# Attention with queries and keys split in the third sweep, operands of 128+128+33 rows, and output gates two tiles ahead

## The chip, the cores and the metric

The kernel runs on one core of a Trainium2 chip. The metric is the device time of one execution in microseconds (us). The change touches five places of one program, so its effect is the sum of several.

## What is computed

The reference is two layers (`DEPTH` 2) of a trunk whose mixer has four parallel branches over one input projection. The 2048 latent tokens and 128 context tokens make 17 tiles of 128. Only the attention branches and the output concern us:

```python
q_a = mla_queries(...)   # 4 heads, 96 wide: RMS norm, gain, rotation of the last 32
k_a, v_a = mla_keys(...) # 4 heads, values 64 wide
q_d, k_d, v_d            # 4 query heads, 2 key heads, 64 wide
s = jnp.einsum('bqgrd,bkgd->bgrqk', qblk, k) * scale
p = jax.nn.softmax(s, axis=-1)
o = jnp.einsum('bgrqk,bkgd->bqgrd', p, v)
out = jnp.concatenate([o_a, o_b, o_c, o_d], axis=-1) @ w_out[l]
x = x + gate * out
```

Latent tokens attend to 128 cached keys and the 2048 latent keys (2176, or 17 tiles of 128); context tokens attend to context alone. We call the 96-wide heads MLA and the 64-wide ones GQA. Exact products are made of parts: an operand a is split into a high part (a rounded copy in the type `fp32r`, which TensorE takes) and a low part (a minus the high part), and a product is high x high + high x low + low x high.

## The kernel before

Each layer runs phase after phase: channels (first sweep over the tiles), gates (second sweep), heads (third sweep), cache, scan, attention and output. The engines are programmed one by one, in written order, and wait for each other by semaphores.

**Third sweep (`heads_phase`).** Per tile of 128 tokens TensorE (PE) projects the tile (`bD`, `bE`; 48 matmuls), DVE takes means and norms (`means`, `latents`), PE makes queries and keys (`bU`, `bK`), DVE normalises and rotates them (`heads`, whose last instruction writes `GR`, L1139), and PE transposes them into PSUM (`bQ`, `bR`: eight transposes of 96 rows; `bG`: three). ACT copies the three results to `QST`, `KST`, `GST` (L1055 to L1060), and then the value projection `bK` to `KV` (L1049). SP's queue stores the copies to `scratch_QT` and `scratch_KT` (L940 to L948), then the values from `KV` (L951). ACT's copies wait until the stores of the tile before have landed, and its copy to `KV` until the values' store has. The work is pipelined: DVE runs `means(n)`, `latents(n)`, `heads(n-1)`.

**Attention (`attention_phase`).** Each of eight heads is two blocks of 1024 queries, a block is 17 units (key tiles u). A unit's scores for 1024 queries go to one of two PSUM tiles `ST` in two halves of 512 columns; ACT turns them into probabilities `Pb` (L2110), DVE adds those up, and PE multiplies by the values (`pv`, L1992). Between them stand the fills (L1917, L1923) of the next block: products of high parts, whose row maxima DVE takes (L2131) and PE turns into a row (`max_row`); the negated maximum is one more row of the operands. In an MLA unit each half is three products of 97 rows:

```python
pe.matmul(out, K1[par][0:RM, ks], Q1[par][0:RM, qs], start=True, stop=False)
pe.matmul(out, K1[par][0:RM, ks], Q2[par][:, qs], start=False, stop=False)
mm = pe.matmul(out, K2[par][:, ks], Q1[par][0:RM, qs], start=False, stop=True)
```

In a GQA unit each half is two products, of 128 and 65 rows. PE takes units in pairs: scores, scores, fill, values of two units, fill. A head's queries and keys are loaded raw by SP (`kraw`, `qraw`) and split while the head before is worked on: `hi` on ACT (L2068, L2071), `lo` on DVE (L2145, L2149), in the first block of a head. At the phase's start PE waits for these loads and for eight memsets on POOL, and then runs the 17 fills of block 0 with no scores between them, each waiting for the reduction of the one before, since all use the PSUM tile `p1`.

**Output (`output_phase`).** Per tile PE transposes the gated branches (`turn`, L2320), ACT copies the high part (`oTh`), DVE subtracts (`low`, L2418), PE multiplies by `w_out` (48 matmuls, L2332 to L2334), DVE scales the result (`Y`, L2434) and POOL adds `X` (L2458). DVE's order is `gates(n+1)`, `low(n+1)`, `Y(n)`: the gates of a tile stand right ahead of its use.

## Time and profile before

| what | value |
|---|---|
| three runs, us | 4556.88, 4564.6, 4570.74 (median 4564.6) |
| profiled execution, us | 4557.84 |
| its span, us | 4556.1, 54296 instructions |
| PE busy | 3877.5 us (85%), 18734 matmuls |
| DVE busy | 3036.5 us (67%) |
| ACT busy | 1430.7 us (31%) |
| POOL busy | 311.7 us (7%) |
| mean granted TensorE clock | 0.894 of full speed |

PE is busy for most of the span; the other engines' busy time matters only where PE waits for them. A stretch with a granted clock under 1 has matmuls at the lower of the two speeds for a part of it.

### The profile page before, as it was taken

What the parts mean: (1) busy time and instruction counts of PE and PEld (TensorE: products, weight loads), DVE (VectorE), ACT (ScalarE), POOL (GpSimd) and SP (SyncE); (2) the same over time, 40 slices, a digit from 0 to 9 for tenths busy, and PEclk for the clock granted to TensorE, in tenths of its full rate; (3) what the DMA queues carried; (4) which work ended last, traced back from release to release, by engine and by line L of the source; (5) the groups of instructions that cost most, each with busy time, mean ns of one, the idle gap of its engine ahead of it and who ended that gap; (6) DMA issues with size and microseconds to landing.
All of it is one profiled execution on the core that took longest, in us unless ns stands there. A gap on an engine that the chain in (4) does not pass through costs nothing. (4 is left out here: it accounts for less than half of the span.)

```text
span 4556.1 us, 54296 instructions
## 1 busy us (share of the span) xinstructions
PE 3877.5 (85%) x18734; PEld 2767.3 (61%) x18734; DVE 3036.5 (67%) x5294; ACT 1430.7 (31%) x2566; POOL 311.7 (7%) x319
## 2 busy tenths in 40 slices
PE   5898979578599999987869897984868999999688
PEld 1897767355456555545759886773545656555366
DVE  1556957467477788856645397674756777888475
ACT  0651123211234444431136211331113444444311
POOL 0000000012100000001210000000220000000022
PEclk8899989767699999998989998995768999999799
DMA  7545445222201111114345353542220101110343
GB/s 289 192 142 154 148 139 143 73 77 60 52 18 27 32 29 29 32 35 170 134 141 187 123 179 119 143 124 73 66 61 22 25 24 38 40 30 11 110 141 117
DMA packets 338139, 427.17 MB, mean 94 GB/s; under 512 B 136808, under 2 KB 276456, under 8 KB 323328
## 3 DMA queue, kind: packets, MB, share of 16 engines
q1 hardware_dynamic: 328128, 353.01, 25.4%
q0 software_dynamic: 9792, 71.31, 5.0%
q8 instruction: 130, 2.13, 0.2%
q14 instruction: 89, 0.73, 0.1%
HBM read 279.84 MB, written 144.37 MB: 93 GB/s over the span
## 5 line engine op out<-in xcount | busy, mean ns | idle before, releaser
L2131 DVE TENSOR_REDUCE attn_mx<-attn_p 128x1 f32<-128x1024 f32 x512 | 625.4, 1222 | 299.1 <-PE attn_p L1923 298.2
L2110 ACT ACTIVATE attn_Pb<-attn_ST 128x1024 f32<-128x1024 f32 x544 | 549.8, 1026 | 860.9 <-PE attn_ST L1980 493.9
L2172 DVE TENSOR_TENSOR attn_acc<-attn_acc,attn_Pb 128x1024 f32<-128x1024 f32 x480 | 584.0, 1217 | 28.4 <-ACT attn_Pb L2110 26.4
L1992 PE MATMUL attn_OT<-attn_Pb,attn_V 128*64 128x512 f32 x2176 | 563.1, 633 | 0.0
L1923 PE MATMUL attn_p<-attn_K,attn_Q 96*128 96x512 f32 (+1 forms) x1024 | 370.7, 444 | 58.2 <-DVE attn_mx L2131 55.4
L1923 PEld LDWEIGHTS attn_p<-attn_K,attn_Q 96*128 96x128 f32 (+1 forms) x1024 | 172.7, 196 | 300.7 <-DVE attn_mx L2131 257.3
L522 PE MATMUL chan_b<-chan_hh,w_in_hi 128*128 128x256 f32 (+1 forms) x1152 | 328.7, 285 | 1.2 <-DVE w_in_lo L381 1.1
L523 PE MATMUL chan_b<-chan_hh,w_in_lo 128*128 128x256 f32 (+1 forms) x1152 | 325.8, 283 | 0.0
L524 PE MATMUL chan_b<-chan_hl,w_in_hi 128*128 128x256 f32 (+1 forms) x1152 | 325.8, 283 | 0.0
L841 DVE SCALAR_TENSOR_TENSOR gate_GY<-gate_win,gate_fw,gate_GY 128x1096 f32<-128x1096 f32 x240 | 311.7, 1370 | 0.4
L1992 PEld LDWEIGHTS attn_OT<-attn_Pb,attn_V 128*64 128x64 f32 x2176 | 132.3, 140 | 249.9 <-issue 207.6
L2332 PE MATMUL out_pY<-out_wh,out_oTh 128*128 128x512 f32 x544 | 227.8, 419 | 24.1 <-issue 24.1
L804 PE MATMUL gate_b<-w_in_hi,gate_ht 128*128 128x512 f32 x544 | 214.1, 394 | 35.3 <-DMA gate_ht<-scratch_HT 35.3
L522 PEld LDWEIGHTS chan_b<-chan_hh,w_in_hi 128*128 128x128 f32 x1152 | 222.2, 193 | 1.6 <-DVE w_in_lo L381 1.6
L523 PEld LDWEIGHTS chan_b<-chan_hh,w_in_lo 128*128 128x128 f32 x1152 | 222.2, 193 | 0.0
L524 PEld LDWEIGHTS chan_b<-chan_hl,w_in_hi 128*128 128x128 f32 x1152 | 222.0, 193 | 0.0
L2334 PE MATMUL out_pY<-out_wh,out_oTl 128*128 128x512 f32 x544 | 221.6, 407 | 0.0
L2333 PE MATMUL out_pY<-out_wl,out_oTh 128*128 128x512 f32 x544 | 221.1, 406 | 0.0
L1982 PE MATMUL attn_ST<-attn_Q,attn_K 128*128 128x512 f32 x544 | 217.8, 400 | 0.2
L1978 PE MATMUL attn_ST<-attn_Q,attn_K 97*128 97x512 f32 x544 | 216.8, 399 | 0.0
L1979 PE MATMUL attn_ST<-attn_Q,attn_K 97*128 97x512 f32 x544 | 215.4, 396 | 0.0
L1983 PE MATMUL attn_ST<-attn_Q,attn_K 65*128 65x512 f32 x544 | 215.4, 396 | 0.0
(337 smaller groups left out, 7330.7 us busy)
## 6 DMA issues: line engine op xcount, KB each, us to landing
gate_ht<-scratch_HT POOLq DMA_DIRECT2D x34, 1024.0 KB, 6.2
head_ht<-scratch_HT POOLq DMA_DIRECT2D x34, 1024.0 KB, 5.8
mod_w<-in_w_mod SPq DMA_DIRECT2D x16, 1536.0 KB, 12.5
...
```

The lines of the kernel that those rows point to most:

```text
L522: pe.matmul(dst, hi[:, c, cols], H, start=(c == 0), stop=False)
L523: pe.matmul(dst, lo[:, c, cols], H, start=False, stop=False)
L524: mm = pe.matmul(dst, hi[:, c, cols], L, start=False, stop=(c == DC - 1))
L841: ins = dve.scalar_tensor_tensor(y, win[i][:, f, k:k + WIN], fw[:, f, k:k + 1], y, ALU.mult, ALU.add)
L1923: mm = pe.matmul(p1[:, c * 512:(c + 1) * 512], Q1[par][0:rows, q0:q0 + P], K1[par][0:rows, k0:k0 + 512], start=True, stop=True)
L1992: mm = pe.matmul(OT[o * HD:(o + 1) * HD, :], V[par][:, kt, :], Pb[unit % NPB][:, o * 512:(o + 1) * 512], start=(kt == 0), stop=(kt == NKT ...
L2110: act.activation(Pb[unit % NPB][:, :], ST[unit % 2][:, :], ACT.Exp).then_inc(q["exp_done"], 1)
L2131: ins = dve.tensor_reduce(mx[:, t, w:w + 1], p1[:, :], AX.X, ALU.max)
L2172: ins = dve.tensor_tensor(sums[:, :], sums[:, :], prob[:, :], ALU.add)
L2332: pe.matmul(pY[par][:, cols], oTh[par][:, c, :], wh[:, c, cols], start=(c == 0), stop=False)
L2333: pe.matmul(pY[par][:, cols], oTh[par][:, c, :], wl[:, c, cols], start=False, stop=False)
L2334: mm = pe.matmul(pY[par][:, cols], oTl[par][:, c, :], wh[:, c, cols], start=False, stop=(c == DC - 1))
```

## The change

1. Third sweep: `QST`, `KST`, `GST` hold a high and a low part. ACT still copies the high parts; DVE subtracts the low ones from the same PSUM tiles (`lows`, three instructions per tile, behind `heads`). PE's next transposes, which overwrite those PSUM tiles, wait for the low parts. SP stores both parts to `QM`, `KM`, `QG`, `KG` (twice the bytes; four GQA stores in place of six). `cache_phase` does the same for the cached keys, with two subtractions.
2. `modulation_phase`: the stores of zeros to the GQA heads' unused rows are gone.
3. Attention: `hi` and `lo` are gone. POOL's queue loads each head's parts straight into the operands: `K1` and `Q1` of 128 rows (96 of high x high, 32 of high x low), `K2` and `Q2` of 128 rows (the other 64 of high x low, 64 of low x high), `K3` and `Q3` of 33 rows (the last 32 of low x high, and the maximum), the 33 at rows 0 to 32 for the first half of the queries and again at rows 64 to 96 for the second. GQA fills are row pairs too: one half of the keys at rows 0 to 63, the other at rows 64 to 127. The fills of block 0 alternate between `p1` and `ST[1]`. Context queries and keys come by 20 loads and four additions on POOL. MLA maxima and their row copies are two instructions each.
4. Output: `gates(n+2)` stand ahead of `low(n+1)` and `Y(n)`; `gates(1)` ahead of `low(0)`; the addition of `X` moves from POOL to DVE; `turn(n+1)` stands in the first half of the product instead of the second, the convolution's transposes at its start.

```diff
-            for h in range(4, NH):
-                sp.dma_start(S.QT[h, HD:QK, :], zeros[:, 0:NT * P]).then_inc(stored, 16)
-                sp.dma_start(S.KT[h, HD:QK, :], zeros[:, :]).then_inc(stored, 16)
...
-                    sp.dma_start(S.KT[0:4, :, key].rearrange("h r t -> r h t"), KST[:, :, :]).then_inc(q["k_stored"], 16)
-                    sp.wait_ge(q["gst_ready"], m + 1 + START)
+                    sp.wait_ge(q["qlow_ready"], m + 1 + START)
+                    sp.dma_start(S.QM[:, :, :, tok].rearrange("s h r t -> r (s h) t"),
+                                 QST[:, :, :, :].rearrange("r s h t -> r (s h) t").bitcast(F32)).then_inc(q["q_stored"], 16)
+                    sp.wait_ge(q["klow_ready"], m + 1 + START)
+                    sp.dma_start(S.KM[:, :, :, key].rearrange("s h r t -> r (s h) t"),
+                                 KST[:, :, :, :].rearrange("r s h t -> r (s h) t").bitcast(F32)).then_inc(q["k_stored"], 16)
+                    sp.wait_ge(q["glow_ready"], m + 1 + START)
                     for o in range(2):
                         part = slice(o * HD, (o + 1) * HD)
-                        sp.dma_start(S.QT[4 + o:NH:2, 0:HD, tok].rearrange("h r t -> r h t"), GST[part, 0:2, :]).then_inc(q["g_stored"], 16)
-                        for h in (4 + 2 * o, 5 + 2 * o):
-                            sp.dma_start(S.KT[h, 0:HD, key], GST[part, 2, :]).then_inc(q["g_stored"], 16)
+                        sp.dma_start(S.QG[o, :, :, :, tok].rearrange("k s r t -> r (k s) t"),
+                                     GST[part, 0:2, :, :].rearrange("r k s t -> r (k s) t").bitcast(F32)).then_inc(q["g_stored"], 16)
+                        sp.dma_start(S.KG[o, :, :, key].rearrange("s r t -> r s t"),
+                                     GST[part, 2, :, :].bitcast(F32)).then_inc(q["g_stored"], 16)
                 if 1 <= n <= NT:
                     sp.wait_ge(q["sq_ready"], n + START)
                     sp.dma_start(S.V[0:4, :, n, :].rearrange("h p d -> p h d"), KV[:, :, NOPE:P]).then_inc(q["v_stored"], 16)
...
                     pe.wait_ge(q["qkr_ready"], n - 1 + START)
-                    pe.wait_ge(q["kst_ready"], n - 2 + START)
+                    pe.wait_ge(q["klow_ready"], n - 2 + START)
...
                     pe.wait_ge(q["gr_ready"], n - 1 + START)
-                    pe.wait_ge(q["gst_ready"], n - 2 + START)
+                    pe.wait_ge(q["glow_ready"], n - 2 + START)
...
+            def lows(m):
+
+                dve.wait_ge(q["qst_ready"], m + 1 + START)
+                dve.tensor_tensor(QST[:, 1, :, :], bQ[0:QK, :].rearrange("p (h t) -> p h t", h=4), QST[:, 0, :, :].bitcast(F32),
+                                  ALU.subtract).then_inc(q["qlow_ready"], 1)
+                dve.wait_ge(q["kst_ready"], m + 1 + START)
+                dve.tensor_tensor(KST[:, 1, :, :], bR[0:QK, :].rearrange("p (h t) -> p h t", h=4), KST[:, 0, :, :].bitcast(F32),
+                                  ALU.subtract).then_inc(q["klow_ready"], 1)
+                dve.wait_ge(q["gst_ready"], m + 1 + START)
+                dve.tensor_tensor(GST[:, :, 1, :], bG[:, 0:3 * P].rearrange("p (k t) -> p k t", k=3), GST[:, :, 0, :].bitcast(F32),
+                                  ALU.subtract).then_inc(q["glow_ready"], 1)
...
+            for n in range(NT + 2):
+                if n <= NT:
+                    means(n)
                 if n < NT:
                     latents(n)
-                if n:
+                if 1 <= n <= NT:
                     heads(n - 1)
+                if n >= 2:
+                    lows(n - 2)
...
+            def load(h):
+
+                par, (a, b) = h % 2, K.qk_loaded[h % 2]
+                if is_mla(h):
+                    khi, klo, qhi, qlo = S.KM[0, h], S.KM[1, h], S.QM[0, h], S.QM[1, h]
+                    keys, toks = slice(0, KEYS), slice(0, LAT)
+                    pool.dma_start(K1[par][0:QK, :], khi[:, keys]).then_inc(a, 16)
+                    pool.dma_start(Q1[par][0:QK, :], qhi[:, toks]).then_inc(a, 16)
+                    pool.dma_start(K1[par][QK:P, :], khi[0:R3, keys]).then_inc(a, 16)
+                    pool.dma_start(Q1[par][QK:P, :], qlo[0:R3, toks]).then_inc(a, 16)
+                    pool.dma_start(K2[par][0:HD, :], khi[R3:QK, keys]).then_inc(b, 16)
+                    pool.dma_start(Q2[par][0:HD, :], qlo[R3:QK, toks]).then_inc(b, 16)
+                    pool.dma_start(K2[par][HD:P, :], klo[0:HD, keys]).then_inc(b, 16)
+                    pool.dma_start(Q2[par][HD:P, :], qhi[0:HD, toks]).then_inc(b, 16)
...
+                        pool.dma_start(K3[par][rows, :], klo[HD:QK, keys]).then_inc(b, 16)
+                        pool.dma_start(Q3[par][rows, :, :], qhi[HD:QK, toks].rearrange("r (b o t) -> r b o t", b=PER, o=2)[:, :, half, :]).then_inc(b, 16)
+                else:
+                    o, pair = h % 2, (h - NMLA) // 2
+                    khi, klo, qhi, qlo = S.KG[pair, 0], S.KG[pair, 1], S.QG[o, pair, 0], S.QG[o, pair, 1]
...
+            load(0)
+            zero, summed, ones = Chain(pool, q["zeroed"]), Chain(pool, q["c_summed"]), Chain(pool, q["ones"])
+            zero(pool.memset(mtm[:, :, :], 0.0))
...
-
-                pool.wait_ge(q["st_done"], (NMLA - 1 + i) * PER * NKT + START)
-                ones(pool.memset(K2[i][HD:RG, :].bitcast(F32), 1.0))
+                for at in (R3, QK):
+                    ones(pool.memset(K3[i][at:at + 1, :].bitcast(F32), 1.0))
+            load(1)
+            for h in range(2, NH):
+                pool.wait_ge(q["st_done"], (h - 1) * PER * NKT + START)
+                if h in (NMLA, NMLA + 1):
+                    zero(pool.memset(K2[h % 2][0:HD, :].bitcast(F32), 0.0))
+                    pool.memset(K2[h % 2][0:1, :].bitcast(F32), 1.0).then_inc(q["ones_set"], 1)
+                load(h)
 
...
+                if B == 0:
+                    out = (p1, ST[1])[r % 2]
+                    if r >= 2:
+                        pe.wait_ge(q["red_done"], r - 1 + START)
+                else:
+                    out = p1
                     pe.wait_ge(q["red_done"], B * NKT + r + START)
                 if r == 0:
...
                     t, w = divmod(r - 1, WIDE)
                     q0 = b * QB + t * P
                     for c in range(2):
                         k0 = w * 1024 + c * 512
-                        mm = pe.matmul(p1[:, c * 512:(c + 1) * 512], Q1[par][0:rows, q0:q0 + P], K1[par][0:rows, k0:k0 + 512], start=True, stop=True)
+                        if is_mla(h):
+                            qt, kt = Q1[par][0:QK, q0:q0 + P], K1[par][0:QK, k0:k0 + 512]
+                        elif c == 0:
+                            qt, kt = Q1[par][0:HD, q0:q0 + P], K1[par][0:HD, k0:k0 + 512]
+                        else:
+                            qt, kt = Q2[par][HD:P, q0:q0 + P], K1[par][HD:P, k0:k0 + 512]
+                        mm = pe.matmul(out[:, c * 512:(c + 1) * 512], qt, kt, start=True, stop=True)
                 mm.then_inc(q["p1_done"], 1)
...
                     out = ST[unit % 2][:, half * 512:(half + 1) * 512]
                     qs = slice(b * QB + half * 512, b * QB + half * 512 + 512)
-                    if is_mla(h):
-                        pe.matmul(out, K1[par][0:RM, ks], Q1[par][0:RM, qs], start=True, stop=False)
-                        pe.matmul(out, K1[par][0:RM, ks], Q2[par][:, qs], start=False, stop=False)
-                        mm = pe.matmul(out, K2[par][:, ks], Q1[par][0:RM, qs], start=False, stop=True)
-                    else:
-                        pe.matmul(out, K1[par][:, ks], Q1[par][:, qs], start=True, stop=False)
-                        mm = pe.matmul(out, K2[par][0:RG, ks], Q2[par][0:RG, qs], start=False, stop=True)
+                    pe.matmul(out, K1[par][:, ks], Q1[par][:, qs], start=True, stop=False)
+                    mm = pe.matmul(out, K2[par][:, ks], Q2[par][:, qs], start=False, stop=not is_mla(h))
+                if is_mla(h):
+                    for half in range(2):
+                        out, rows = ST[unit % 2][:, half * 512:(half + 1) * 512], slice(half * HD, half * HD + R3 + 1)
+                        mm = pe.matmul(out, K3[par][rows, ks], Q3[par][rows, b, :], start=False, stop=True)
                 mm.then_inc(q["st_done"], 1)
 
...
-                if not last:
-                    gates(n + 1, 1 - par, j + par)
+            def body(n, par, j, more, ahead):
+                if ahead:
+                    gates(n + 2, par, j + 1)
+                if more:
                     low(n + 1, 1 - par)
                 dve.wait_ge(y_done, n + 1 + START)
                 dve.wait_ge(stored[par], j * 16 + START)
-                emit(dve.tensor_tensor(Y[par][:, :], pY[par][:, :], gate[:, 1 if last else 0, :], ALU.mult), tch, dve, n + 1)
+                emit(dve.tensor_tensor(Y[par][:, :], pY[par][:, :], gate[:, 0 if more else 1, :], ALU.mult), tch, dve, n + 1)
+                dve.wait_ge(x_loaded[par], j * 16 + 16 + START)
+                emit(dve.tensor_tensor(Y[par][:, :], X[par][:, :], Y[par][:, :], ALU.add), y_ready, dve, n + 1)
 
```

**DVE in the third sweep.** The end of one tile's `heads` and the start of the next tile's `means`, before:

```order
L1084 TENSOR_TENSOR head_t<-head_GN,head_rp 128x384 [waits head0_s5_done,head0_gn_ready]
L1088 TENSOR_TENSOR head_t<-head_GN,head_rp 128x12x16 x2
L1139 TENSOR_TENSOR head_GR<-head_t 128x384 [waits head0_g_steps]
L1094 TENSOR_REDUCE head_ss<-head_gsq 128x6 [waits head0_e3_ready]
L1096 TENSOR_REDUCE head_ss<-head_qsq 128x4 [waits head0_sq_ready]
```

and the same place of the changed kernel:

```order
L1083 TENSOR_TENSOR head_t<-head_GN,head_rp 128x384 [waits head0_s5_done,head0_gn_ready]
L1087 TENSOR_TENSOR head_t<-head_GN,head_rp 128x12x16 x2
L1138 TENSOR_TENSOR head_GR<-head_t 128x384 [waits head0_g_steps]
L1147 TENSOR_TENSOR head_QST<-head_bQ,head_QST 96x512 [waits head0_qst_ready]
L1150 TENSOR_TENSOR head_KST<-head_bR,head_KST 96x512 [waits head0_kst_ready]
L1153 TENSOR_TENSOR head_GST<-head_bG,head_GST 128x3x128 [waits head0_gst_ready]
L1093 TENSOR_REDUCE head_ss<-head_gsq 128x6 [waits head0_e3_ready]
L1095 TENSOR_REDUCE head_ss<-head_qsq 128x4 [waits head0_sq_ready]
```

The three subtractions stand between `GR` and the next means; they belong to the tile before the one whose `GR` they follow.

**SP's queue in the third sweep.** The stores of one tile up to the values of the next, before:

```order
L940 DMA scratch_QT<-head_QST 96x4x128 [waits head0_qst_ready]
L942 DMA scratch_KT<-head_KST 96x4x128 [waits head0_kst_ready]
L946 DMA scratch_QT<-head_GST 64x2x128 [waits head0_gst_ready]
L948 DMA scratch_KT<-head_GST 64x128 x2
L946 DMA scratch_QT<-head_GST 64x2x128
L948 DMA scratch_KT<-head_GST 64x128 x2
L951 DMA scratch_V<-head_KV 128x4x64 [waits head0_sq_ready]
```

and now:

```order
L936 DMA scratch_QM<-head_QST 96x8x128 [waits head0_qlow_ready]
L939 DMA scratch_KM<-head_KST 96x8x128 [waits head0_klow_ready]
L944 DMA scratch_QG<-head_GST 64x4x128 [waits head0_glow_ready]
L946 DMA scratch_KG<-head_GST 64x2x128
L944 DMA scratch_QG<-head_GST 64x4x128
L946 DMA scratch_KG<-head_GST 64x2x128
L950 DMA scratch_V<-head_KV 128x4x64 [waits head0_sq_ready]
```

The store of the values now stands behind stores that wait for DVE's three subtractions.

**PE in an MLA block.** A changed stretch of two units (L2034, L2035: 128 rows; L2039: the two 33-row products; L2048: values):

```order
L1978 MATMUL attn_p<-attn_K,attn_Q 128x512 x2
L2034 MATMUL attn_ST<-attn_Q,attn_K 128x512
L2035 MATMUL attn_ST<-attn_Q,attn_K 128x512
L2034 MATMUL attn_ST<-attn_Q,attn_K 128x512
L2035 MATMUL attn_ST<-attn_Q,attn_K 128x512
L2039 MATMUL attn_ST<-attn_Q,attn_K 128x512 x2
```

The five rows of scores then come once more, another fill and the values follow. Before, six products (L1978, L1979, L1980, twice) stood in place of these four and the pair.

## Rows read from the trace of the kernel before

**Rows 1.** Windows; columns: us, busy of PE, PEld, DVE, ACT, POOL, clock, DMA, GB/s.

```profile
590.00:868.00 278.00, 237.69 (x1156) 189.85 (x1156) 177.67 (x574) 89.09 (x289) 7.92 (x15) 0.94 0.47 128
1150.00:1217.00 67.00, 29.21 (x89) 19.56 (x89) 27.25 (x25) 9.04 (x22) 12.50 (x8) 0.55 0.25 58
1217.00:1650.00 433.00, 428.81 (x1860) 259.99 (x1861) 328.21 (x292) 176.90 (x223) 1.90 (x1) 0.97 0.12 29
4300.00:4550.00 250.00, 217.61 (x974) 174.86 (x974) 166.37 (x418) 29.01 (x62) 60.78 (x46) 0.96 0.36 124
```

**Rows 2.** Timeline of one tile of the third sweep: start, us, engine, line, tiles.

```profile
739.39 0.56 DVE L1139 TENSOR_TENSOR head_GR<-head_t 128x384 f32<-128x384 f32 x1
740.00 0.55 PE L1008 MATMUL head_bG<-ident,head_GR 128*128 128x128 f32 x3 [1.01 <-DVE head_GR L1139]
740.38 1.46 PE L1018 MATMUL head_bU<-head_wuq,head_LT 96*128 96x384 f32 x4
743.12 0.59 ACT L1049 ACTIVATE head_KV<-head_bK 128x512 f32<-128x512 f32 x1
744.03 0.55 DVE L1096 TENSOR_REDUCE head_ss<-head_qsq 128x4 f32<-128x384 f32 x1 [3.62 <-ACT head_ksq L1050]
754.00 0.56 DVE L1139 TENSOR_TENSOR head_GR<-head_t 128x384 f32<-128x384 f32 x1
```

**Rows 3.** Group of DVE's subtraction from PSUM in the output phase.

```profile
L2418 DVE TENSOR_TENSOR out_oTl<-out_pT,out_oTh x9: 1224/1224/1226, 4370.6 to 4492.1; 128x1024 fp32r<-128x1024 f32 x9
```

**Rows 4.** SP's queue in the same tile, and the values' landing (source L951).

```profile
745.38 0.61 SPq L946 DMA_DIRECT2D scratch_QT<-head_GST  x1
749.26 0.59 SPq L951 DMA_DIRECT2D scratch_V<-head_KV  x1
DMA to landing us min/median/max: 1.9/5.5/7.3
```

**Rows 5.** DMA view, third sweep: KB each, median us to landing.

```profile
head_ht<-scratch_HT POOLq DMA_DIRECT2D x15, 1024.0 KB, 5.8
scratch_QT<-head_QST SPq DMA_DIRECT2D x17, 192.0 KB, 2.1
```

**Rows 6.** PE's timeline in an MLA block: fill, scores of two units, fill.

```profile
1407.43 0.74 PE L1923 MATMUL attn_p<-attn_K,attn_Q 96*128 96x512 f32 x2
1408.01 0.40 PE L1978 MATMUL attn_ST<-attn_Q,attn_K 97*128 97x512 f32 x1
...
1410.75 0.63 PE L1923 MATMUL attn_p<-attn_K,attn_Q 96*128 96x512 f32 x2
```

**Rows 7.** PE's timeline in the scan: 128 rows, then 64, then 128.

```profile
1011.88 0.39 PE L1624 MATMUL fwd_pY<-fwd_xdt,fwd_L 128*128 128x64 f32 x2
1012.20 0.49 PE L1593 MATMUL fwd_pG<-fwd_X 64*128 64x128 f32 x4
1012.62 1.12 PE L1598 MATMUL fwd_pO<-scan_Sp,fwd_X 128*128 128x512 f32 x2
```

**Rows 8.** Attention of layer 0: one maximum per block; a GQA head's key subtraction.

```profile
L2137 DVE TENSOR_REDUCE attn_mtm<-attn_mx x8: 168/179/181, 1213.3 to 1598.4; 128x8 f32<-128x24 f32 x8
L2137 DVE TENSOR_REDUCE attn_mtg<-attn_mx x8: 179/179/180, 1651.0 to 1988.0; 128x8 f32<-128x24 f32 x8
L2145 DVE TENSOR_TENSOR attn_K<-attn_kraw,attn_K x6: 1287/1289/1289, 1673.7 to 1874.7; 64x1088 fp32r<-64x1088 f32 x6
```

**Rows 9.** Timeline of the attention's start in layer 0.

```profile
1165.85 1.94 PE L1917 MATMUL attn_p<-attn_K,attn_Q 96*128 96x128 f32 x8 [22.14 <-POOL attn_Q L1898]
1171.71 1.22 PE L1923 MATMUL attn_p<-attn_K,attn_Q 96*128 96x512 f32 x2 [1.32 <-DVE attn_mx L2131]
1174.25 1.22 PE L1923 MATMUL attn_p<-attn_K,attn_Q 96*128 96x512 f32 x2 [1.32 <-DVE attn_mx L2131]
1221.59 1.03 ACT L2110 ACTIVATE attn_Pb<-attn_ST 128x1024 f32<-128x1024 f32 x1 [5.04 <-PE attn_ST L1980]
```

**Rows 10.** Chain that ended last, output of layer 1: first and last transposes of 16.

```profile
4311.14 0.87 PE out_pT L2320 x8
...
4534.49 1.09 PE out_pT L2320 x8
```

**Rows 11.** SP's queue at the program's start: the first of eight stores of zeros.

```profile
63.12 0.43 SPq L243 DMA_DIRECT2D scratch_QT<-mod_zeros  x1
```

279 lines of the change are left out of this document (134 added, 145 removed).

## The prediction

> **What bounds the kernel now.** I read the page's busy shares first, then windows phase by phase, then timelines at the places that the change touches. Windows [rows 1] show four different limits. In the attention's blocks (1217 to 1650) PE is busy for 428.8 of 433.0 us and DVE for 328.2: there only PE's own instructions count. In the third sweep (590 to 868) PE is busy for 237.7 of 278.0, DVE for 177.7 and ACT for 89.1: no engine is full, a loop of waits through PE, ACT and DVE sets the pace. The attention's start (1150 to 1217) has PE busy for 29.2 of 67.0 us at a clock of 0.55. In the output (4300 to 4550) PE is busy for 217.6 of 250.0 us.
>
> **Third sweep.** One tile takes 14.61 us, from one `GR` (739.39) to the next (754.00) [rows 2]. Call G the end of `GR`, 739.95. PE's `bG` follows at once and `bU` starts at G+0.43; ACT's copy to `KV` comes at G+3.17, the means at G+4.08 [rows 2], and from there DVE runs almost unbroken to the next `GR`. So what moves the copy to `KV` or the means moves the tile. The three new subtractions stand right behind `GR`. `GR` itself costs 0.56 for 384 columns [rows 2], a subtraction from PSUM of 1024 columns 1.22 [rows 3]; on that line 512 columns cost 0.69. The low parts are then ready at G+1.38 (keys) and G+1.94 (GQA). Two chains start from there:
> - PE: its eight transposes, before the change already done when `GR` ends, now wait for the keys' low part. `bG` takes (740.38-740.00)/3 = 0.13 for each transpose [rows 2], so eight take 1.0 and `bG` 0.38: `bU` starts at G+2.8 instead of G+0.43, +2.4 us.
> - SP: four GQA stores wait for G+1.94; six issues from 745.38 to 749.26 took 0.65 each [rows 4], so the values' store behind them is issued at G+4.55. It lands at least 1.9 us later [rows 4], at G+6.45, and ACT's next copy to `KV` waits for that. Ahead of the values go 3 x 384 KB from G+0.7 on; at the rate of the 1024 KB load, 5.8 us [rows 5], they take 6.5 us and end at G+7.2. ACT's copies of the next tile's high parts, ahead of `KV` in ACT's order, wait for these same landings.
>
> I take G+6.9 for the copy to `KV`, against G+3.17: +3.7 us per tile. Ends: +2.4 (only PE's chain) and +6.9 (the values land after 5.5 us, the median [rows 4], at G+10.05). Sixteen periods and 2 us more at the end for the last tile: 61 per layer, **+122** in both (81 to 225). DVE has no cover to give: its idle time here is the wait for ACT [rows 2]. The two subtractions of the cache phase stand on its chain, 1 us per layer: **+2**.
>
> **MLA scores.** Twelve products lie between 1408.01 and 1410.75, 0.228 each [rows 6]; a unit's six take 1.37. Now it has four of 128 rows, at the same price since a product's time goes by its columns (96 and 97 rows cost the same here), 0.91, and a pair. What the pair costs no row shows directly. At best its two products run fully at once, 0.23. At worst they run one after the other, 0.46. To this comes the change between products of 128 rows and of 64. Rows of the scan have it: two products of 128 rows and 64 columns take 0.32 from 1011.88 to the first product of 64 rows at 1012.20, although four such in a row (of 64 rows) take 0.42 [rows 7], 0.105 each; so 0.11 is lost. There weights set the pace already; behind products of 512 columns, whose weights load in their shadow, a load of about 0.105 comes into the open too. In the attention's rows the fill behind the values (64 columns wide) takes 1408.01-1407.43 = 0.58 for two products of 0.228, 0.12 over [rows 6]. So a change costs 0.12 to 0.21, and there are two per unit. That makes 0.91+0.23+0.24 = 1.38 to 0.91+0.23+0.42 = 1.56, or, with products one after the other, up to 1.79. I take 1.54: the scan's rows are the only ones with that very change. +0.17 for 17 units of 8 blocks in 2 layers, 272 units: **+48** (0 to +115). Without any price for the change it is 272 x -0.23 = -62.
>
> The Trainium skill ("TensorEngine Tiling (Array Packing)", "Theoretical Speedup") gives up to twice the speed for a dimension of at most 64; by this alone the sum would get -62 in place of +48. The same page ("Key Properties") says that changing the tiling mode drains TensorE; the scan's rows agree, with 0.11 us lost.
>
> The second reduction of 0.18 [rows 8] and the second row copy stand in the chain at each of 16 MLA blocks' ends: 0.35 each, **+5**.
>
> **GQA blocks.** PE's scores stay four products per unit. A block takes (1988.0-1651.0)/7 = 48.1 us [rows 8]. The splitting of the next head goes: 4 subtractions of up to 1.29 us [rows 8] for each of three heads, 15.5 per layer on DVE. The MLA blocks had theirs hidden behind a full PE; a GQA unit has a third fewer scores, and DVE is nearer. I count half, -8 per layer (0 to -15). Fills as row pairs save 0.23 and cost two changes of 0.12 to 0.21 per pair beside the scores, near nothing, -0.05: -3 per layer. **-22** in all (+10 to -36).
>
> **The attention's start.** The first fill comes at 1165.85 after 22.1 us of idle, put down to POOL's memsets; fills then follow every 2.54 us (1171.71, 1174.25), and the first probabilities come at 1221.59 [rows 9]. With two PSUM tiles the pace is DVE's 1.2 us for 1024 columns [rows 3], so up to 17 x 1.3 = 22 us per layer go. Against this: head 0's first operands, 2.1 MB, and 1.5 MB of context parts now come in together, and at 177 KB per us [rows 5] that is 20 us, as long as the wait before; then PE's context scores, behind the fourth fill, wait for four POOL additions after the last of 20 loads. I take -12 per layer, **-24** (0 to -44).
>
> **Output.** 15 periods from 4311.14 to 4534.49 make 14.89 us each [rows 10], of which PE is busy for 217.6/250 = 0.87 [rows 1], 12.96, at a clock of 0.96; at full clock 12.4. With gates two tiles ahead PE waits for `low` alone. DVE is busy for 166.4/250 x 14.89 = 9.9 [rows 1], and with the addition of 1.2 for 11.1: under PE's, so PE sets the pace, 12.5. -2.4 in 16 periods is -38; ahead of the first product now stands one more set of gates, 9.9-2 x 1.22 = 7.4 us: -31 per layer, **-62** (-45 to -75). POOL loses its addition, and nothing waits for POOL.
>
> **Program start.** Eight issues of 0.43 us and their gaps [rows 11], ahead of the first weights: **-4**.
>
> **Sum.** 122+2+48+5-22-24-62-4 = +65. The profiled execution took 4557.8, 6.8 under the median of the three runs, and the sum is made against it: **4623 us**. A change of less than 0.3% (14 us) can't be told from none.
>
> **Rivals.**
> 1. *The pair costs one product, nothing for the change* (the other side). For it: the values' products are narrower tiles too, and cost only 0.12 per change. Against: the scan's rows. -110 on the sum: **4513**. It decides from a unit of 1.26 us downwards (-31 in all in place of +48), where the whole becomes faster by more than 14. The Trainium skill's speedup of up to twice is this rival. Chance 0.17.
> 2. *The third sweep is bound by PE's chain alone, and a change costs 0.12*: the GQA stores are four instead of six, and land in time. 65-41-45 = -21 at both, +20 and +24 with one: 4537 to 4582, most of it **4562**. Against: the values' store is queued behind `glow_ready` in any case. Chance 0.15, 0.12 of it within 0.3%.
> 3. *The values' store lands late* (5.5 us as before, behind twice the bytes), *or the pair's products run one after the other*: +103 or +67, **4690 to 4726**. For the former: the median landing before. Against: the 1024 KB load, with which they collided, is issued later. Chance 0.15.
> 4. *The output doesn't get faster*, since DVE, with addition and gates in line, is late with `low`: +62, **4685**. Against: 11.1 of 12.5 us. Chance 0.06.
>
> The forecast, 4582 to 4665, keeps 0.47. So faster 0.17, same 0.12, slower 0.71. The range from 4525 to 4700 leaves out most of rival 1 and the upper part of rival 3; the forecast's own is 4582 to 4665.
>
> **What would show it.** Third sweep: `GR` to `GR` near 18.3 us, with the copy to `KV` 6.9 after `GR`, and ACT or DVE released by a store's landing; at 17.0 PE's chain alone holds. MLA blocks near 58 us instead of (1598.4-1213.3)/7 = 55.0 [rows 8]; under 51 rival 1 holds. The first probabilities some 12 us earlier after the phase's start. Output transposes 12.5 us apart. The prediction is wrong as a whole if the third sweep keeps its 14.6 us, or if MLA blocks get shorter.

## Result and profile after

| | median us | runs |
|---|---|---|
| kernel before | 4563.35 | 4 (4556.88 to 4570.74) |
| changed kernel | 4676.36 | 4 (4667.62 to 4678.93) |

The ratio is 1.0244, with a 95% interval of 1.0223 to 1.0265: the change costs 113 us. The forecast was 4623, with a range from 4525 to 4700: the side was right, the cost came out at nearly twice the 60 us that this makes.

The profiled execution took 4675.45 us. Its page, the first lines:

```profile
span 4673.1 us, 54162 instructions
## 1 busy us (share of the span) xinstructions
PE 3919.9 (84%) x18734; PEld 2662.4 (57%) x18734; DVE 3015.0 (65%) x5386; ACT 1361.8 (29%) x2502; POOL 316.4 (7%) x435
```

PE is busy for 42 us more and waits for 75 us more. Which phase that is, the windows tell (the same columns as in [rows 1]: us, then busy of PE, PEld (its weight loads), DVE, ACT, POOL, granted clock, DMA, GB/s):

```profile
587.00:935.00 348.00, 259.79 (x1156) 206.37 (x1156) 205.63 (x626) 91.56 (x289) 9.01 (x17) 0.87 0.45 127
1227.00:1299.00 72.00, 33.75 (x103) 23.60 (x104) 23.30 (x23) 5.52 (x20) 25.69 (x33) 0.52 0.94 184
1299.00:1761.00 462.00, 456.53 (x1878) 222.57 (x1877) 314.13 (x286) 163.30 (x214) 23.62 (x36) 0.96 0.18 37
1761.00:2106.00 345.00, 342.15 (x1565) 174.69 (x1563) 289.62 (x261) 156.53 (x214) 8.46 (x17) 1.00 0.19 40
4450.00:4600.00 150.00, 143.49 (x670) 116.16 (x670) 111.53 (x311) 21.66 (x47) 17.50 (x22) 0.98 0.45 155
```

The third sweep (the first row) has the same 1156 matmuls as before [rows 1], in 348 us instead of 278; the clock fell from 0.94 to 0.87. The MLA blocks (third) are full of PE as before. In the output (fifth) PE is now busy for 0.96 of the time, before for 0.87 [rows 1].

Each phase's length, from its first to its last instruction in the two traces and summed over both layers, against the terms of the prediction:

| term | predicted | measured | lengths, before to changed, layer 0 and layer 1 |
|---|---|---|---|
| third sweep | +122 | +149 | 273.4 to 347.8, 273.1 to 348.1 |
| cache phase | +2 | +2 | 16.7 to 17.9, 16.0 to 16.9 |
| MLA blocks, their ends | +53 | +52 | 434.7 to 462.6, 434.9 to 458.5 |
| GQA blocks | -22 | -47 | 368.4 to 345.0, twice |
| attention's start | -24 | +6 | 68.8 to 71.2, 69.1 to 73.1 |
| output | -62 | -46 | 290.1 to 268.2, 289.9 to 266.0 |
| program start | -4 | +1 | first sweep starts at 109.0, then 109.7 |
| sum | +65 | +117 | spans: 4556.1 to 4673.1 |

**Third sweep.** The timeline of one tile of the changed kernel:

```profile
773.29 0.56 DVE L1138 TENSOR_TENSOR head_GR<-head_t 128x384 f32<-128x384 f32 x1
773.77 0.68 DVE L1147 TENSOR_TENSOR head_QST<-head_bQ,head_QST 96x512 fp32r<-96x512 f32 x1
775.19 0.61 PE L1002 MATMUL head_bQ<-ident,head_QKt 128*96 128x128 f32 x4 [1.62 <-DVE head_KST L1150]
776.23 1.46 SPq L946 DMA_DIRECT2D scratch_KG<-head_GST  x1
776.41 1.46 PE L1017 MATMUL head_bU<-head_wuq,head_LT 96*128 96x384 f32 x4
779.06 1.05 SPq L950 DMA_DIRECT2D scratch_V<-head_KV  x1
782.02 0.60 ACT L1048 ACTIVATE head_KV<-head_bK 128x512 f32<-128x512 f32 x1 [2.77 <-DMA scratch_V<-head_KV]
782.93 0.55 DVE L1095 TENSOR_REDUCE head_ss<-head_qsq 128x4 f32<-128x384 f32 x1 [6.96 <-ACT head_ksq L1049]
792.89 0.56 DVE L1138 TENSOR_TENSOR head_GR<-head_t 128x384 f32<-128x384 f32 x1
```

Compare with [rows 2], counting from `GR`'s end (773.85). The subtraction takes the 0.68 that was worked out. PE's transposes wait for the second one; `bU` starts at +2.56 instead of +0.43. But ACT's copy to `KV` comes at +8.2, released by the landing of the values' store, which SP issued at +5.2 behind the stores that wait for DVE. The two chains of the prediction are both there, and SP's is the later one, by more than forecast. Over the tiles of both layers the copy comes 7.3 to 8.8 us after `GR`, and a tile takes 18.9 us on average.

Two tiles of the same sweep, each from `GR` to `GR`, the second of them the one above:

```profile
637.70:657.30 19.60, 16.43 (x68) 12.75 (x68) 11.95 (x37) 5.23 (x17) 0.53 (x1) 0.83 0.46 133
773.30:792.90 19.60, 13.90 (x70) 10.90 (x68) 11.95 (x37) 6.67 (x24) 0.53 (x1) 1.00 0.48 134
```

They take the same 19.6 us at granted clocks of 0.83 and 1.00: while SP's chain is the later one, the fallen clock isn't what makes these tiles long.

**MLA blocks.** PE's timeline around the first of two row pairs:

```profile
1502.18 0.39 PE L2035 MATMUL attn_ST<-attn_Q,attn_K 128*128 128x512 f32 x1
1502.50 0.50 PE L2039 MATMUL attn_ST<-attn_Q,attn_K 33*128 33x512 f32 x2
1502.93 0.50 PE L2034 MATMUL attn_ST<-attn_Q,attn_K 128*128 128x512 f32 x1
1503.27 0.39 PE L2035 MATMUL attn_ST<-attn_Q,attn_K 128*128 128x512 f32 x1
```

Read the distances between starts, not the durations, since matmuls overlap. A product of 128 rows is followed 0.23 later by its like [rows 6]; here the last one ahead of the pair takes 0.32, the pair 0.43, the first one behind it 0.34. The pair with its two changes (a change is the step from products of 128 rows to a pair, or back) thus costs 0.09+0.43+0.11 = 0.63; the forecast had 0.23+0.42 = 0.65, from the scan.

**The attention's start.** The first fill, POOL's first addition of context parts, and PE's context scores:

```profile
1241.40 1.97 PE L1966 MATMUL attn_p<-attn_K,attn_Q 96*128 96x128 f32 x8 [22.62 <-DMA attn_Q<-scratch_QM]
...
1259.17 2.59 POOL L1930 TENSOR_TENSOR attn_cQ<-attn_cQ 96x512 f32<-96x512 f32 x2 [24.41 <-DMA attn_cK<-scratch_KG]
...
1264.48 4.08 PE L1986 MATMUL attn_ST<-attn_cK,attn_cQ 96*128 96x128 f32 x16 [17.38 <-POOL attn_cK L1930]
```

PE idles 22.6 us ahead of the first fill, as before [rows 9], now for a load; then again 17.4 us ahead of the context scores.

**Output.** What DVE waits for inside a tile's gates, and PE for behind them:

```profile
4521.30 0.15 DVE L2443 TENSOR_SCALAR out_vv<-out_vv 128x1 f32<-128x1 f32 x1 [1.60 <-ACT out_sq L2395]
...
4528.80 0.41 PE L2350 MATMUL out_pT<-ident,out_C 128*128 128x128 f32 x2 [0.83 <-DVE out_oTl L2458]
```

### The profile page after: what moved, and what is told of

The parts are those of the page before. It is cut to its first block and busy times, and to the rows that moved or that the text cites. A ratio compares the mean times of both kernels' runs of the same rounds, so it can differ in the third digit from the quotient of the medians.

```text
span 4673.1 us, 54162 instructions
## 1 busy us (share of the span) xinstructions
PE 3919.9 (84%) x18734; PEld 2662.4 (57%) x18734; DVE 3015.0 (65%) x5386; ACT 1361.8 (29%) x2502; POOL 316.4 (7%) x435
## 5 line engine op out<-in xcount | busy, mean ns | idle before, releaser
L2172 DVE TENSOR_REDUCE attn_mx<-attn_p 128x1 f32<-128x1024 f32 x496 | 607.4, 1224 | 332.5 <-PE attn_p L1978 325.5
L2048 PE MATMUL attn_OT<-attn_Pb,attn_V 128*64 128x512 f32 x2176 | 554.9, 625 | 0.0
L2034 PE MATMUL attn_ST<-attn_Q,attn_K 128*128 128x512 f32 x1088 | 464.6, 427 | 0.2
L2035 PE MATMUL attn_ST<-attn_Q,attn_K 128*128 128x512 f32 x1088 | 432.0, 397 | 0.0
L1978 PE MATMUL attn_p<-attn_K,attn_Q 64*128 64x512 f32 (+1 forms) x992 | 314.6, 484 | 14.9 <-DVE attn_mx L2172 14.1
L1978 PEld LDWEIGHTS attn_p<-attn_K,attn_Q 64*128 64x128 f32 (+1 forms) x992 | 126.0, 193 | 285.4 <-DVE attn_mx L2172 204.6
L2034 PEld LDWEIGHTS attn_ST<-attn_Q,attn_K 128*128 128x128 f32 x1088 | 207.0, 190 | 115.1 <-issue 68.2
L2048 PEld LDWEIGHTS attn_OT<-attn_Pb,attn_V 128*64 128x64 f32 x2176 | 130.0, 137 | 229.1 <-issue 180.2
L2035 PEld LDWEIGHTS attn_ST<-attn_Q,attn_K 128*128 128x128 f32 x1088 | 207.6, 191 | 35.9
```

Of the source, the lines that this page charges most:

```text
L1978: mm = pe.matmul(out[:, c * 512:(c + 1) * 512], qt, kt, start=True, stop=True)
L2034: pe.matmul(out, K1[par][:, ks], Q1[par][:, qs], start=True, stop=False)
L2035: mm = pe.matmul(out, K2[par][:, ks], Q2[par][:, qs], start=False, stop=not is_mla(h))
L2048: mm = pe.matmul(OT[o * HD:(o + 1) * HD, :], V[par][:, kt, :], Pb[unit % NPB][:, o * 512:(o + 1) * 512], start=(kt == 0), stop=(kt == NKT ...
L2172: ins = dve.tensor_reduce(mx[:, t, w:w + 1], made[:, :], AX.X, ALU.max)
```

## Experiments

All are the changed kernel with the edit shown, unless said otherwise. Times are medians; behind each stands its ratio to the kernel before, with the 95% interval. The phases follow each other, so a block or a tile is read in the trace by itself.

**1. The values' store first.**

```diff
+                if 1 <= n <= NT:
+                    sp.wait_ge(q["sq_ready"], n + START)
+                    sp.dma_start(S.V[0:4, :, n, :]...).then_inc(q["v_stored"], 16)
                 if n >= 2:
                     m = n - 2
...
-                if 1 <= n <= NT:
-                    sp.wait_ge(q["sq_ready"], n + START)
-                    sp.dma_start(S.V[0:4, :, n, :]...).then_inc(q["v_stored"], 16)
```

> The changed kernel with one edit: in the third sweep SP issues the store of the values (from KV) ahead of the stores of queries and keys instead of behind them. In the changed kernel a tile takes 19.4 us and ACT's copy to KV comes 8.2 us after GR's end, released by the landing of the values' store. Theory A (two chains, the later one is SP's: the store waits behind six issues that wait for DVE's subtractions): the copy then follows PE's chain alone, at 5.4 us after GR, the tile takes 16.7 us, the third sweep 348 - 16 x 2.7 = 305 us, the whole about 4676 - 86 = 4590 us. Theory B (the doubled bytes of queries and keys, 1.15 MB a tile, hold the tile up wherever the values' store stands, because ACT's copies wait for their landing too): the sweep stays above 335 us. Theory C (DVE's three subtractions themselves make the tile longer, 1.9 us): no change in the tile either, since they stay where they are.

4646.07 us, 1.0188 (1.0171 to 1.0205) of before; the sweep 333.5 us. That is 14 us of the 43 forecast. The windows of two neighbouring tiles, each from `GR` to `GR`, tell why:

```profile
731.50:748.20 16.70, 13.56 (x68) 10.91 (x68) 11.96 (x36) 5.32 (x17) 0.53 (x1) 1.00 0.56 156
748.20:767.80 19.60, 16.40 (x68) 12.72 (x68) 11.97 (x37) 5.24 (x18) 0.53 (x1) 0.83 0.46 132
```

The first takes exactly the 16.7 us of theory A; the second, with the same 68 matmuls, 19.6 at a clock of 0.83. In both PE waits some 3.2 us for DVE's subtraction. Theory A is right on the order of waits (ACT waits for PE here, no longer for a store), but leaves out the clock that PE loses: here, where PE's own chain is the later one, the lower clock does lengthen the tile, by 2.9 us.

**2. PE makes the next queries and keys first** (with edit 1):

```diff
+                if 1 <= n <= NT:
+                    pe.wait_ge(q["lt_ready"], n + START)
...
+                    pe.matmul(bK[:, :], LT[:, 2, :], wukv[:, :], start=True, stop=True).then_inc(q["s2_done"], 1)
                 if n >= 2:
                     pe.wait_ge(q["qkr_ready"], n - 1 + START)
                     pe.wait_ge(q["klow_ready"], n - 2 + START)
```

> The kernel with the values' store first, and one more edit in the third sweep: PE makes the next tile's queries and keys (bU, bK) ahead of the eight transposes that wait for DVE's low part of the keys, instead of behind them. With the values' store first alone, tiles took 16.7 us when PE kept its full clock and 18.3 to 19.6 when it was at the lower one behind its 3.2 us of idle; the sweep took 334 us. Theory A (what is left is PE's chain from GR through the subtractions and transposes to bU and bK, and the clock lost to PE's idle ahead of it): ACT's copy to KV no longer depends on GR, PE's idle shrinks, and the tile takes what DVE or PE need, 13 to 14 us; the sweep 235 to 255 us, under the 273 us of the kernel before; the whole about 4646 - 2 x 85 = 4475 us. Theory B (stores and subtractions set the pace in another way: ACT's copies of the high parts wait for landings): the sweep stays above 300 us.

4485.14 us, 0.9834 (0.9813 to 0.9854): faster than the kernel before. The group of `GR` in the first layer (minimum, median, maximum in ns, then the first and last start):

```profile
L1138 DVE TENSOR_TENSOR head_GR<-head_t x17: 557/558/559, 624.0 to 834.5; 128x384 f32<-128x384 f32 x17
```

(834.5-624.0)/16 = 13.2 us a tile, against 19.0 in the changed kernel; the sweep takes 254.4 us. DVE's three subtractions are all still there. Theory A holds.

**3. The second edit without the first.**

> The changed kernel with PE's bU and bK ahead of the transposes, and the values' store left behind the queries' and keys'. Theory A (two chains set the copy to KV, and the later one in the changed kernel is the values' store, landing at G+8.1): nothing is won, the sweep stays at 335 to 350 us, the whole at 4660 to 4680, although the same edit brought 80 us per layer once the store stood first. Theory B (PE's chain alone was the cause): the sweep falls to 255 to 280 us.

4654.88 us, 1.021 (1.0193 to 1.0227); the sweep 340.7 us. The group of `GR`:

```profile
L1138 DVE TENSOR_TENSOR head_GR<-head_t x17: 557/558/560, 625.2 to 922.3; 128x384 f32<-128x384 f32 x17
```

That is 18.6 us a tile. With 1 alone 14 us of 348 go, with 2 alone 7, with both 93. So two chains of about the same length lie side by side, and neither is worth much without the other.

**4. The same edit on the kernel before.**

> The kernel before with one edit, PE's bU and bK ahead of the transposes (SP's order and all else as it was). It tells how much of the gain in the third sweep is the edit's and how much the split costs once it is hidden. PE and DVE need 11 to 12.5 us a tile without the three subtractions. Theory A (PE's chain behind GR sets the pace of the kernel before too): the tile takes 12.5 to 13.4 us, the sweep 235 to 252 us instead of 273, the whole about 4560 - 60 = 4500 us. Theory B (the values' store, landing 14.8 us after GR there, holds it): 265 to 273 us, no change.

4507.7 us, 0.9885 (0.9869 to 0.9902); the sweep 245.5 us instead of 273.4. Theory A holds. The split version with both edits takes 254.4: where it is well hidden, the split costs 9 us per layer, not 75.

**5. The rest of 33 rows as a product of 65 rows, no row pair.**

```diff
-                        out, rows = ST[...], slice(half * HD, half * HD + R3 + 1)
-                        mm = pe.matmul(out, K3[par][rows, ks], Q3[par][rows, b, :], start=False, stop=True)
+                        out, rows = ST[...], slice(0, HD + 1)
+                        mm = pe.matmul(out, K3[par][rows, ks], Q3[par][rows, b, half * 512:(half + 1) * 512], ...)
```

> The changed kernel with the last 33 rows of an MLA product no longer as a row pair: each half of the queries takes a product of 65 rows at rows 0 to 64, of which rows 33 to 64 are zero on both sides, so that no product of another tile height stands among the scores. Product count as before (six per unit); one maximum and one row copy per block again. Theory A (changing between products of 128 and of 64 rows costs about 0.2 us each way, more than the pair saves): MLA blocks 55.0 us instead of 58.03, GQA blocks unchanged at 44.7, the whole 15 x 3 = 45 us less than 4676. Theory B (the 3 us more per block come from other things that changed, operands of 128 rows instead of 97 or loads into the operands at the same time): blocks stay at 57 to 58 us.

4616.77 us, 1.013 (1.0113 to 1.0147). The group of the maxima, one in each of six MLA blocks:

```profile
L2179 DVE TENSOR_REDUCE attn_mtm<-attn_mx x6: 178/180/181, 1343.5 to 1617.2; 128x8 f32<-128x24 f32 x6
```

(1617.2-1343.5)/5 = 54.7 us a block, against 58.0 in the changed kernel. Theory A: the pair, with what stands around it, costs more than the product that it saves. How much of the 3.3 us is the pair's, the granted clock tells. One of these blocks, from one maximum to the next, then three of the kernel before:

```profile
1343.50:1398.88 55.38, 54.98 (x239) 33.05 (x238) 39.31 (x35) 20.55 (x27) 0.00 (x0) 0.97 0.02 5
1269.74:1323.95 54.21, 53.79 (x236) 32.49 (x234) 39.32 (x35) 19.83 (x27) 0.00 (x0) 0.97 0.14 36
1323.95:1379.86 55.91, 55.51 (x243) 32.94 (x242) 43.60 (x39) 24.97 (x32) 0.00 (x0) 0.97 0.06 15
1379.86:1432.40 52.54, 52.12 (x236) 32.26 (x234) 39.32 (x36) 19.83 (x27) 0.00 (x0) 1.00 0.15 36
```

Here blocks take 55.4 us at a clock of 0.97 and 53.7 at 1.00, in turn, while the changed kernel's 58.0 are all at 0.97; at the same clock the difference is 2.6 us a block. On average these blocks are no longer than the 54.9 of the kernel before. But there every second block carried a head's splitting (the third row: DVE has four instructions more), and took 55.9 where the one without took 54.2 at the same clock. So that operands of 128 rows cost nothing is not shown: against a block without splitting these are 1.2 us longer.

**6. Both halves in the same 33 rows.** `slice(0, R3 + 1)` in place of `slice(0, HD + 1)` in the kernel of 5.

> As the kernel with 65 rows, but both halves' products take rows 0 to 32 only, so both have the lower tile height and lie in the same rows: they can't run at once, and the changes of height remain. Theory A (the pair in the changed kernel runs at once, 0.23 us for two, and the changes cost the rest): a unit costs 0.23 us more than in the changed kernel, blocks 58.0 + 17 x 0.23 - 0.35 = 61.6 us. Theory B (the pair already ran one after the other, and the change of height costs little): blocks stay at 57.7 us.

4737.05 us, 1.039 (1.0372 to 1.0407). The same group, five blocks:

```profile
L2179 DVE TENSOR_REDUCE attn_mtm<-attn_mx x5: 179/179/179, 1363.5 to 1610.6; 128x8 f32<-128x24 f32 x5
```

61.8 us a block, forecast 61.6. In the changed kernel the two products do run at once: in its trace they start 0.003 us apart, here 0.34.

**7. The pairs of two units together.**

```diff
                     for v in range(u, min(u + 2, NKT)):
                         if B * NKT + v >= 2:
                             pe.wait_ge(q["exp_done"], B * NKT + v - 1 + START)
                         scores(B, v)
+                    for v in range(u, min(u + 2, NKT)):
+                        pair(B, v)
```

> The changed kernel with the row pairs of two MLA units behind each other: the 128-row products of both units first, then both pairs. That makes two changes of tile height for two units instead of four, everything else the same. Theory A (0.2 us for each change): 8 x 0.4 = 3.2 us less, MLA blocks 54.8 us, the whole about 4676 - 48 = 4628. Theory B (it is not the change that costs but the pair's own products, or weights that come into the open for each product): blocks stay within 1 us of 58.0. A third outcome, blocks longer than 58, would mean that ACT's probabilities of the first unit, now ready later, have come onto the path.

4616.94 us, 1.0126 (1.011 to 1.0143). Two maxima in each of six blocks:

```profile
L2188 DVE TENSOR_REDUCE attn_mtm<-attn_mx x12: 155/161/168, 1345.7 to 1617.8; 128x4 f32<-128x12 f32 x12
```

54.4 us a block on average, 54.7 most of them, at a clock of 0.97 like the 58.0 (one of 53.1 is at 1.00); the forecast was 54.8. Two changes fewer per two units, eight times in a block, save 3.3 us: 0.4 for two. Theory A holds for the number of changes.

**8. GQA fills of 128 rows again.**

```diff
-                        elif c == 0:
-                            qt, kt = Q1[par][0:HD, q0:q0 + P], K1[par][0:HD, k0:k0 + 512]
-                        else:
-                            qt, kt = Q2[par][HD:P, q0:q0 + P], K1[par][HD:P, k0:k0 + 512]
+                        else:
+                            qt, kt = Q1[par][:, q0:q0 + P], K1[par][:, k0:k0 + 512]
```

> The changed kernel with one edit in the attention: the fills of GQA blocks are again products of 128 rows, as in the kernel before, instead of row pairs. GQA blocks took 48.1 us on average before (45.9 to 50.5), 44.7 in the changed kernel. Theory A (the gain came from the splitting that left ACT and DVE, and the row pairs save next to nothing, since the change of height takes back what they save): blocks take 44.7 to 45.6 us, the whole no more than 14 us over 4676. Theory B (the row pairs bring most of it): blocks 46.5 to 48 us, the whole 25 to 45 us over 4676.

4695.96 us, 1.0295 (1.0275 to 1.0316), 20 us over the changed kernel, 6 over theory A's bound on the whole. The maxima of the eight GQA blocks:

```profile
L2177 DVE TENSOR_REDUCE attn_mtg<-attn_mx x8: 178/178/178, 1754.9 to 2074.9; 128x8 f32<-128x24 f32 x8
```

(2074.9-1754.9)/7 = 45.7 us a block, 1 more than in the changed kernel, 2.4 less than before [rows 8]. The row pairs bring 1 us of the 3.4, the rest 2.4. What these 2.4 are, blocks of the kernel before tell; the last row is a block of this run:

```profile
1700.62:1746.15 45.53, 44.89 (x202) 26.15 (x204) 39.12 (x35) 19.23 (x27) 0.00 (x0) 1.00 0.17 39
1796.96:1844.13 47.17, 46.53 (x202) 26.55 (x204) 39.12 (x35) 19.25 (x27) 0.00 (x0) 0.96 0.17 35
1844.13:1893.30 49.17, 46.58 (x208) 25.96 (x204) 43.49 (x39) 26.42 (x34) 0.00 (x0) 1.00 0.14 33
1892.30:1937.95 45.65, 45.24 (x206) 25.71 (x204) 38.96 (x35) 19.83 (x28) 0.07 (x1) 1.00 0.03 7
```

A block without splitting took 45.5 us at a clock of 1.00, nearly as long as a block here. Splitting added 3.6 (third row), in three of the seven; a clock of 0.96 or 0.97 added 1.6 (second row), in four of the seven, while here all are at 1.00. So of the 17 us of seven blocks some 11 are the splitting and 6 the clock. Theory A in kind. The whole is over its bound because the fills of the first GQA block stand in the last MLA block, which takes 58.0 us here in both layers and 54.5 and 53.0 in the changed kernel: with 0.9 for each of 14 blocks that makes 21 us, against 20 measured. Why row pairs are worth more in that block is not shown.

**9. Head 0's other operands and the context later.**

```diff
-            load(0)
+            load(0, 0)
...
                     summed(pool.tensor_tensor(...))
+            load(0, 1)
...
-                if r == 3:
+                if r == 8:
                     context_scores()
```

> The changed kernel with one edit at the attention's start: POOL loads only head 0's first operands (K1, Q1) at once, adds the context's parts, and only then loads the others (K2, Q2, K3, Q3); and PE, DVE and ACT take the context's steps five fills later (scores behind the ninth fill instead of the fourth). In the changed kernel PE stood idle for 18 us behind the fourth fill, until POOL's additions at 1264.5, which waited for the last of 20 context loads. Theory A (the context loads are late because head 0's other 2.6 MB share the DMA engines with them): the first probabilities come 15 to 18 us earlier in each layer, the whole about 4676 - 33 = 4643 us. Theory B (SP's own 20 issues are what is late): the wait only shrinks by the five fills, 6 us per layer, about 4664 us.

4629.33 us, 1.0144 (1.0123 to 1.0166), 47 us less than the changed kernel. POOL's first addition and PE's context scores:

```profile
1245.40 2.60 POOL L1934 TENSOR_TENSOR attn_cQ<-attn_cQ 96x512 f32<-96x512 f32 x2 [15.62 <-DMA attn_cK<-scratch_KG]
...
1252.51 3.91 PE L1991 MATMUL attn_ST<-attn_cK,attn_cQ 96*128 96x128 f32 x16
```

The additions come 13.8 us earlier than at 1259.17, in a phase that starts at nearly the same time, and PE doesn't wait for them. Of these 10.7 are SP's issues: the last of the 20 goes out at 1239.52 instead of 1250.20, since four of them had taken 1.4 to 5.1 us in place of 0.6 beside POOL's loads. From the phase's first instruction to the first probabilities it is 54.3 us instead of 71.2 (17 less; 18.8 in the second layer). Theory A: the context loads were late for head 0's other operands beside them (2.9 MB by the trace, not 2.6). The median fell by 11 us more than these 36, the profiled execution by 4 more; the rest stays open.

**10. The square sum first.** ACT's body in the output phase:

```diff
+                if more and not first:
+                    square(n + 1, 1 - par, j + par)
                 act.wait_ge(t_done, n + 1 + START)
                 act.wait_ge(y_done, ...)
                 act.activation(oTh[par][:, :, :], pT[par][:, :], ACT.Copy).then_inc(ot_ready, 1)
-                if more and not (isinstance(n, int) and n == 0):
-                    square(n + 1, 1 - par, j + par)
+                if more and not first:
+                    tanh(n + 1, 1 - par, j + par)
```

> The changed kernel with one edit in the output phase: ACT takes the square sum of a tile ahead of its copy oTh of the tile before, instead of behind it. In the changed kernel a tile takes 13.0 us; DVE waits 1.6 us in each for that square sum, which stands behind ACT's wait for PE's transposes, and PE then waits 0.8 us for DVE's low part. Theory A (this wait makes DVE's loop the bound of the output phase): DVE's loop shrinks to 11.5 us, PE becomes the bound, 12.4 us a tile, the output phase 258 instead of 267 us, the whole about 4676 - 17 = 4659 us. Theory B (PE is the bound already): no change within 3 us.

4649.85 us, 1.0188 (1.0165 to 1.021). The chain that ended last, two of its transposes, 13 tiles apart:

```profile
4458.12 0.87 PE out_pT L2358 x8
...
4615.63 0.87 PE out_pT L2358 x8
```

(4615.63-4458.12)/13 = 12.1 us a tile instead of 13.0; the phase takes 259.2 and 254.2 us, 9 and 12 less. Theory A.

**11. All edits that gained.**

> The changed kernel with all edits that gained by themselves: values' store first and PE's bU and bK first (third sweep), row pairs of two units together (MLA), head 0's other operands and the context later (attention's start), square sum first (output). The phases don't overlap, so the gains should add: 4485 (third sweep) - 36 (start) - 18 (output) - 50 (MLA blocks 54.8) = about 4380 us, 4% under the kernel before. If the sum falls short by more than 15 us, one edit takes from another.

4374.65 us, 0.9596 (0.958 to 0.9612). The gains add, 5 us beyond the forecast.

**12. The same, with the pairs right ahead of the values.**

```diff
-                    for v in range(u, min(u + 2, NKT)):
-                        pair(B, v)
                     if u == 2 and B:
                         denominators(B - 1)
...
                     if u < NKT - 1 and not last:
                         fill(B + 1, u + 1)
+                    for v in range(u, min(u + 2, NKT)):
+                        pair(B, v)
```

> The same, with the two row pairs moved behind the second fill, right ahead of the values' products. Theory A (the price is for leaving the products of 128 rows and 128 columns: pair and values both are other shapes, so one change of 0.1 to 0.2 falls away in two units): MLA blocks 53.0 to 54.0 us, the whole 12 to 27 us under the other kernel. Theory B (each change of shape costs by itself, whatever the shapes): no change within 5 us.

**4318.77 us, 0.9477 (0.946 to 0.9495)**: 5.2% under the kernel before, and 56 us under 11. PE's timeline, the second fill, four products of the two pairs, the values, the next fill:

```profile
1307.40 0.63 PE L1983 MATMUL attn_p<-attn_K,attn_Q 96*128 96x512 f32 x2
1307.96 0.74 PE L2051 MATMUL attn_ST<-attn_Q,attn_K 33*128 33x512 f32 x4
1308.63 1.94 PE L2060 MATMUL attn_OT<-attn_Pb,attn_V 128*64 128x512 f32 x8
1310.50 0.73 PE L1983 MATMUL attn_p<-attn_K,attn_Q 96*128 96x512 f32 x2
```

The blocks, from the maxima as above:

```profile
L2193 DVE TENSOR_REDUCE attn_mtm<-attn_mx x12: 156/162/167, 1226.7 to 1482.6; 128x4 f32<-128x12 f32 x12
```

51.2 us, 3.5 less; the forecast was 0.7 to 1.7 less. It would be easy to read two changes saved in this. But two blocks of 11, and then one of 12, show that the clock differs too:

```profile
1235.04:1288.14 53.10, 52.52 (x242) 28.01 (x240) 39.37 (x36) 19.92 (x28) 0.00 (x0) 1.00 0.02 6
1288.14:1342.87 54.73, 54.15 (x242) 28.59 (x240) 39.36 (x37) 19.92 (x28) 6.10 (x12) 0.97 0.53 110
1277.83:1329.00 51.17, 50.90 (x242) 28.64 (x240) 39.67 (x36) 19.84 (x28) 6.09 (x12) 1.00 0.57 117
```

In 11 most blocks are at 0.97: the clock falls to its lower level right behind the 16 one-column products that sum up the probabilities (1300.35 to 1302.25), and the next eight products of the values take 2.96 us instead of 1.94. In 12 it doesn't fall there; why is not shown. At a clock of 1.00 the new place saves 53.1-51.2 = 1.9 us, and the clock saves the other 1.6. The timeline agrees: from the pairs' start to the values' it is 0.67, where two pairs need 2 x 0.23, so the step from pairs to values has its price, the same as from a fill to the values (0.67 for two fills, 1342.63 to 1343.30 in the changed kernel). In 11 two units had four changes (scores to pairs, pairs to fill, fill to values, values to fill), here three (fill to pairs, pairs to values, values to fill): one of 0.2 us falls away. Theory A, count included; what it left out is the clock.

## Why the prediction was right or wrong

- **Side and cause: right.** The third sweep and the MLA blocks lengthen, GQA and output shorten, and the former outweigh the latter.
- **MLA scores: right**, +52 against +53. Taking the scan's rows (the only ones with a change between 128 and 64 rows) instead of the values' gave 0.65 for the pair; 0.63 was measured. Experiments 5, 6 and 7 confirm its parts apart: the products run at once, and the changes cost 0.2 each. The Trainium skill ("TensorEngine Tiling (Array Packing)", "Key Properties") says that a change of tiling mode drains the engine; experiment 7 agrees, with 0.4 us for two changes fewer. Its "Theoretical Speedup" of up to twice holds for the pair's own products (experiment 6: 3.8 us a block more without it) and is more than eaten by the changes as the change places them. Rival 1 is out. That the total agrees to 1 us is in part luck. "The MLA blocks had theirs hidden behind a full PE" was wrong: the blocks with splitting were 1.7 us longer than those without at the same clock, and against the latter the changed kernel's are 3.8 longer, not 3.3. Each layer's first block grew by 6.6 and 4.2 us (its clock fell from 0.89 to 0.81 and 0.85), the last, whose fills are GQA's row pairs, by 1.9 and 0.4, the others by 3.1. And 0.17 x 272 is 46, not 48.
- **Third sweep: mechanism right, size short** (+122, measured +149). The step that failed is "I take G+6.9 for the copy to `KV`": it was G+8.2 in the tile shown and G+7.3 to G+8.8 over all. Six issues of 0.65 each had been the measure, but four now took 3.5 us, 0.88 each, one of them 1.46; and ACT's copy, released by the landing, came 3.0 us behind the issue in that tile (2.1 in most), not 1.9. That makes +4.2 per tile instead of +3.7, 16 of the missing 27 us; the other 11 are the sweep's ends, where 2 us per layer were counted and 7 came. The clock, which fell from 0.94 to 0.87, is no part of it: tiles at 0.83 and 1.00 took the same 19.6. It has a price, 2.9 us in a tile, only once SP's chain is out of the way (experiment 1). The sentence that ACT's copies of the high parts stand ahead of `KV` was wrong, and so is their order in the description of the kernel before: in ACT's queue they come behind it (782.02 for `KV`, 782.78 for `QST`). Rival 2 (PE's chain alone) is refuted by experiment 3. Of rival 3 little came true: the values' store landed after 2.1 us in most tiles and 3.6 at most, never after 5.5.
- **GQA: too small** (-22, measured -47). "I count half" of the DVE's 15.5 us per layer gave 8; the splitting cost 11, and a clock that no longer falls in these blocks brought 6 that no term had. The fills brought 1 us in each of seven blocks (7), where I had put 3 per layer (experiment 8).
- **Attention's start: wrong** (-24, measured +6). The step that failed is "I take -12 per layer". The pace of the fills did double (1.27 us each), but PE waited 17.4 us for the context, where -12 out of 22 leaves 10: the loads of head 0's other operands, left out of the sum of bytes, went out at the same time. Experiment 9 shows it. Without that wait the start is 14.5 us shorter than before (54.3 against 68.8), not 22, so the faster fills brought less than counted too; why stays open.
- **Output: short** (-62, measured -46). "PE sets the pace, 12.5" was wrong: DVE did, at 13.0. It is busy for 9.7 of them (111.53/150 x 13.0, not the 11.1 of the sum) and waits 1.6 for a square sum that ACT takes behind another tile's copy; the rest are mostly short gaps between its instructions. This is rival 4 in a small form; busy time alone gave DVE a slack that it had not. Experiment 10 brings 12.1.
- **Program start: wrong**, no gain from eight issues less: they had not been on the path.

The errors of start, output, sweep and program start are 30+16+27+5, those of GQA and MLA take 25 and 1 back: 52 us, the distance from the sum (+65) to the spans (+117). That the total stayed inside the range owes something to GQA's error, which went the other way: 4676+25 is 4701, at the range's end.
